# Two projection units computed chunk by chunk, and a new split of projection pieces over the steps

### Which function is being tuned?

```python
h = x @ w_in                                   # (2048 x 1024) @ (1024 x 3080)
q, k, v, z, b, a, c_q, c_kv, k_r = jnp.split(h, IN_SPLITS, axis=-1)
qkv = jax.nn.silu(causal_dwconv(jnp.concatenate([q, k, v], -1), conv_w))
...
beta = jax.nn.sigmoid(b)
g = -jnp.exp(a_log) * jax.nn.softplus(a + dt_bias)
o_gdn = gated_delta_rule(q, k, v, g, beta)     # chunked: triangular solve, then a scan over the state
...
o_mla = mla_attention(q_nope, q_rope, k_nope, k_rope, v_m)
x = layer_norm(ALPHA * x + concat([o_gdn, o_mla]) @ w_out, ln1_g, ln1_b)
gate, up = jnp.split(x @ w_gate_up, 2, axis=-1)
x = layer_norm(ALPHA * x + (silu(gate) * up) @ w_down, ln2_g, ln2_b)
return x + jax.nn.sigmoid(x @ w_ple_gate) * (p_i @ w_ple)
```

### What was edited?

The last two units of the first block (9 and 10) take their pieces in turns, chunk by chunk, in place of one after the other. The first three steps have 30, 30 and 26 pieces in place of 22 each, and the 178 that remain are spread over steps 3 to 11, 19 or 20 each. The number of pieces, the rings and the order of everything else in a step stay.

```diff
 LATE_PIECES = (18, 18, 18, 18, 16)
+FIRST_PIECES = (30, 30, 26)
...
     pieces = [(u, k) for u in range(len(units)) for k in range(KD)]
+    pair = KD * (N_FULL - 2)
+    pieces[pair:pair + 2 * KD] = [(N_FULL - 2 + j, k) for k in range(KD) for j in range(2)]
     steps = [(-1, N_FULL * KD)]
-    full = len(pieces) - N_FULL * KD - sum(LATE_PIECES)
-    steps += [(r, full * (r + 1) // LATE - full * r // LATE) for r in range(LATE)]
+    steps += list(enumerate(FIRST_PIECES))
+    full = len(pieces) - N_FULL * KD - sum(FIRST_PIECES) - sum(LATE_PIECES)
+    share = LATE - len(FIRST_PIECES)
+    steps += [(len(FIRST_PIECES) + r, full * (r + 1) // share - full * r // share) for r in range(share)]
     steps += [(LATE + i, count) for i, count in enumerate(LATE_PIECES)]
```

### Where does the old version spend its time?

One profiled execution on the slowest core, in us unless ns is written; L12 is line 12 of the kernel. 1 busy time (PEld: TensorE's weight loads), 2 busy tenths in 40 slices (PEclk: granted clock), 3 DMA queues, 4 the chain that ended last, 5 costly groups with the idle time before them and its releaser, 6 DMA issues. The chain is left out here.

```text
span 1036.7 us, 15343 instructions; the slowest of 8 cores (1025.0 to 1036.7 us)
## 1 busy us (share of the span) xinstructions
PE 902.8 (87%) x5434; PEld 774.8 (75%) x5434; DVE 639.2 (62%) x1251; ACT 481.7 (46%) x1037; POOL 273.5 (26%) x572
## 2 busy tenths in 40 slices
PE   5997959989999999999945657799879899999986
PEld 4786748778878888888932535688868899998875
DVE  4783668577876796778536673444437855555473
ACT  4474635555565555654146352332335644444331
POOL 4800464255544554575301230000000000000001
PEclk9998979999999999979956667999999999999999
DMA  7346122531232222322017303000009566666601
GB/s 210 113 118 180 53 56 75 166 98 55 77 116 86 75 75 50 104 61 78 6 30 196 94 1 143 1 1 1 1 3 332 184 185 182 197 210 188 198 21 41
DMA packets 53947, 105.11 MB, mean 101 GB/s; under 512 B 22508, under 2 KB 23788, under 8 KB 53488
## 3 DMA queue, kind: packets, MB, share of 16 engines
q1 hardware_dynamic: 53872, 104.13, 33.3%
HBM read 94.28 MB, written 9.83 MB: 100 GB/s over the span
## 5 line engine op out<-in xcount | busy, mean ns | idle before, releaser
L569 PE MATMUL pre_h<-pre_x_hi,pre_w_lo 128*128 128x512 f32 (+1 forms) x440 | 185.9, 423 | 19.1 <-DVE pre_w_lo L1019 10.7
L571 PE MATMUL pre_h<-pre_x_hi,pre_w_hi 128*128 128x512 f32 (+1 forms) x440 | 166.0, 377 | 0.0
L570 PE MATMUL pre_h<-pre_x_lo,pre_w_hi 128*128 128x512 f32 (+1 forms) x440 | 165.3, 376 | 0.0
L2296 DVE TENSOR_TENSOR tail_w_lo<-early_w_raw,tail_w_hi 128x1024 fp32r<-128x1024 f32 x84 | 101.6, 1223 | 60.9 <-ACT tail_w_hi L2215 60.9
L2215 ACT ACTIVATE tail_w_hi<-early_w_raw 128x1024 fp32r<-128x1024 f32 x84 | 87.6, 1056 | 58.1 <-PE tail_low_ps L2157 29.7
L569 PEld LDWEIGHTS pre_h<-pre_x_hi,pre_w_lo 128*128 128x128 f32 x440 | 85.3, 194 | 38.0 <-DVE pre_w_lo L1019 11.5
L1019 DVE TENSOR_TENSOR pre_w_lo<-pre_w_raw,pre_w_hi 128x1024 fp32r<-128x1024 f32 x55 | 73.0, 1329 | 64.5 <-ACT pre_w_hi L795 64.5
L2155 PE MATMUL tail_low_ps<-tail_xT_hi,tail_w_lo 128*128 128x256 f32 x352 | 100.5, 285 | 1.2 <-DVE tail_xT_lo L2349 1.2
L2156 PE MATMUL tail_low_ps<-tail_xT_lo,tail_w_hi 128*128 128x256 f32 x352 | 100.3, 285 | 0.0
L2157 PE MATMUL tail_low_ps<-tail_xT_hi,tail_w_hi 128*128 128x256 f32 x352 | 100.3, 285 | 0.0
L571 PEld LDWEIGHTS pre_h<-pre_x_hi,pre_w_hi 128*128 128x128 f32 x440 | 85.0, 193 | 15.6
(11 more groups left out here) (344 smaller groups left out, 2064.0 us busy)
## 6 DMA issues: line engine op xcount, KB each, us to landing
early_w_raw<-w_tail SPq DMA_DIRECT2D x84, 512.0 KB, 4.2
pre_w_raw<-w_in SPq DMA_DIRECT2D x55, 512.0 KB, 4.4
pre_x_raw<-xT SPq DMA_DIRECT2D x32, 256.0 KB, 5.7
scratch_blocks_L<-pre_L SPq DMA_DIRECT2D x12, 256.0 KB, 2.4
scratch_hT<-pre_lat_out SPq DMA_DIRECT2D x8, 256.0 KB, 6.0
lat_kv<-scratch_hT SPq DMA_DIRECT2D x4, 512.0 KB, 7.9
tail_affine<-affine SPq DMA_DIRECT2D x2, 1024.0 KB, 9.2
lat_w_raw<-w_uq SPq DMA_DIRECT2D x3, 512.0 KB, 7.3
```

The source lines that it names most:

```text
L569: pe.matmul(acc, w_lo[:, slot, ws], x_hi[:, k, cols], start=(k == 0), stop=False)
L570: pe.matmul(acc, w_hi[:, slot, ws], x_lo[:, k, cols], start=False, stop=False)
L571: op = pe.matmul(acc, w_hi[:, slot, ws], x_hi[:, k, cols], start=False, stop=(k == KD - 1))
L2296: dve.tensor_tensor(w_lo[:, u % RING], w_raw[:, u % RAW], w_hi[:, u % RING].bitcast(F32), ALU.subtract).then_inc(w_lo_done, 1)
```

### What were the times without the change?

| what | us |
|---|---|
| median of 3 runs | 1041.51 (1038.38 to 1041.59) |
| the profiled execution | 1038.43 |
| its span on the slowest core (5) | 1036.7 |
| TensorE busy in the span | 902.8 (87%) |
| VectorE busy | 639.2 (62%) |
| ScalarE busy | 481.7 (46%) |
| GpSimd busy | 273.5 (26%) |

### Did it help?

The edit cost 0.53% of the run time.

The changed kernel takes 1046.42 us (median of 9 runs), the kernel before 1041.25 us; the ratio is 1.0053, with a 95% interval of 1.0037 to 1.0070. It is slower by half a per cent. The profiled execution has a span of 1044.4 us on its slowest core (core 2; before, core 5 with 1036.7 us).

The account below looks back on a forecast made before the run. TensorE was taken to bound the kernel, so time is won only where it stands still: -7 us at the first solve, +1 at the switch to block 1, +1 in later steps, some 5 us faster: 1036 us, range 1029 to 1042.

Parts of the forecast that it names:

- TensorE bounds the middle steps: Middle steps: TensorE busy 25.00 of 25 us; nine later steps lose 20 pieces, 13.6 us, with 1 us lost to new waits.
- Nothing else changes when pieces move: Moving pieces between steps: an unstated assumption; the forecast gave no term for the switch to block 2.
- the wait for U goes, and 4 to 5 us of the wait for Z stay: First solve: the 4.85 us wait for U vanishes; of 6.59 us for Z, 4 to 5 us stay as VectorE's backlog.
- U comes some 6 us later: Chain from step 0 to U: later by 7 added pieces, about 5 us, plus 1 us from the switch.
- Interleaving loses about 1 us: Switch to block 1: unit 11 needs unit 9's bank, so TensorE starts near 85, before worth 83.9; about 1 us lost.
- The first load, taken to land near 82.7 us: Switch to block 1: chunks freed some 5 us earlier, estimated 2.5 us for the loads, landing near 82.7 instead of 85.24.
- The gain up to the first solve, 7 us less 1 us: Up to the first solve: about 7 us gained on its waits, about 1 us lost at the switch to block 1.
- a way there, ending at 1046 us: Slower case, chance 0.11: late bank stalls TensorE over 7 us, step 0 chain moves too, shorter later steps wait on VectorE.

### Why was the prediction wrong?

The prediction was 1036 us, faster by 5 us; measured were 1046.42 us against 1041.25 us, slower by 0.53% (0.37 to 0.70%). **The main cause is the new split of the pieces, not the interleaving.** The split alone took 1049.75 us, 1.0062 (1.0027 to 1.0098) of the kernel before; the interleaving of units 9 and 10 alone 0.9986 (0.9947 to 1.0025).

Where the split loses is read from a marker, the start of TensorE's matmul over tile m's gates, which comes once in each step m. A piece is 0.68 us of TensorE. The split takes 19 pieces, 12.9 us, out of the steps between the markers of tiles 3 and 12, and this stretch gets only 6.7 us shorter, while the early steps get 12.1 us longer up to tile 3. The difference, 5.4 us, is the loss.

Point by point:

- *TensorE bounds the middle steps (busy 25.00 of 25 us), so the nine later steps give back nearly all of 13.6 us; 1 us is lost to new waits.* This is the step that failed. That an engine is never idle with 22 pieces a step does not say how far the step shrinks with 20. 6.2 us were lost between tiles 3 and 12: TensorE stood still there for 7.6 us, before for 3.4 us, and the rest lies in slower matmuls, at a mean granted clock of 0.985 in place of 1.000. It waited for VectorE, in the solve (5.8 us in place of 2.3 us) and in the update of the state (1.7 in place of 0.9 us). Two kernels with 30, 30 and 28 pieces in the first steps bear this out. With eight steps of 22 behind them and one of none, TensorE had at most 0.5 us idle from one tile to the next between tiles 4 and 11, and by tile 10 this kernel was 7.8 us ahead at equal work of the one with 19 or 20 in each of the nine; part of that may be that the switch to block 3 is back on a step boundary. The step left with no piece then took its own time: from tile 10 to 12 it had 15.0 us less work than the kernel before and was 7.1 us shorter (41.5 against 48.6 us). Both ways a piece taken out gave back about half.
- *Nothing else changes when pieces move.* This was not said but assumed, and 4.0 us were lost from tile 2 to 3. With 22 pieces a step block 1 ended with step 3 exactly (88 + 4 x 22 = 176). With 30, 30 and 26 it ends two pieces into step 3, and five loads of x chunks for block 2 stand in the DMA queue behind loads that wait 3.5 us for a store. TensorE stood still for 3.19 us and got a lower clock (0.86 and 0.80 in the 20 us from 180 us on). With two pieces more in step 2 it was busy throughout that stretch. The trace shows the price of the wait for the store: everything behind it on that queue is held for 3.5 us. The Trainium skill, page "DMA: Bandwidth & Descriptors", section "Two DMAs through the same engine are not ordered", asks for just such a wait of the issuing engine when a load reads what an earlier store wrote. The two pieces more brought tile 3 forward by 3.4 us and tile 12 by 0.4 us, so this is not a loss that stands by itself.
- *At the first solve TensorE waits for U and for Z, two matrices that VectorE writes; the wait for U goes, and 4 to 5 us of the wait for Z stay.* The first half was right. The second was mis-sized: Z was waited for 10.77 us (10.5 to 12.1 us on the eight cores), against 6.59 us for Z and 4.85 us for U before. The added pieces end one unit more ahead of Z, and each unit brings VectorE a weight split and a convolution, and ScalarE and the DMA queue their part: from U to Z it took 13.7 us in place of 9.0 us. With Z made ahead of that backlog the changed kernel took 1041.84 us, 1.0002 (0.9962 to 1.0042) of the kernel before. The same edit to the kernel before gave 0.9985 (0.9944 to 1.0025), so even without this wait the split does not pay.
- *U comes some 6 us later.* It came 1.1 us later (median over the cores, 133.5 against 132.4 us).
- *Interleaving loses about 1 us, since unit 11 must wait for the PSUM bank that unit 9 leaves behind chunks 4 to 6.* The order was right: TensorE started at 84.72 us, after that copy at 84.04 us. The sign was wrong. The first load, taken to land near 82.7 us, landed at 80.47 us, 2.7 us after its issue, before 7.8 us, and the wait shrank from 6.14 to 3.46 us. Not seen ahead was the order on the DMA queue: in the kernel before two 256 KB stores went out ahead of the loads, with the interleaving they go out behind the first four. With the interleaving alone TensorE stood still 1.8 us less up to tile 0 (4.1 against 5.9 us); by the first solve most of this was waited for again, and at tiles 2 and 12 it neither lost nor won (149.8 against 149.9 us, 416.5 against 416.6 us).
- *The gain up to the first solve, 7 us less 1 us.* Measured were 4.8 us (8.1 us later with 12.9 us more work done at tile 2): near by luck, from terms that were each wrong.

The prediction gave slower a chance of 0.11 and named a way there, ending at 1046 us: the late bank stalls TensorE for over 7 us, the chain from step 0 moves with it, and the shorter later steps wait on VectorE. Only the last of the three came. The stall was 3.46 us and U 1.1 us late, so that 1046 us was hit is luck too.

The three losses of the split, at Z, at the switch to block 2 and in the thin steps, do not add up: Z made early gives back 5.3 of the 5.4 us by itself, and taking the late switch, or the late switch and the thin steps, away as well gives no more. Why is open: every kernel with Z made early, the kernel before among them, reaches tile 12 at 416.7 to 417.0 us, where the kernel before as it was has 416.6 us.

### What carries over to other kernels?

Before work is moved from one step to another, ask what a step costs without it: a step where TensorE is busy all the time can still be held by its chains after a tenth of its work is gone, and here it gave back half of what was taken out. Work moved in front of a wait brings its own splits, copies and loads along, on the engine that the wait is for; count those, as the wait moves with them. And in-order queues make the place of a transition against the step's other transfers part of the schedule: a count per step that happened to end a block with a step was worth a stop of 3 us, though later waits took the gain back here.

### What did the runs show of the hardware?

The four chunk loads of 256 KB at the first switch, the same in both kernels, began to land 2.7 us after the first issue in one (77.79 to 80.47 us, core 2) and 7.8 us in the other (77.43 to 85.24 us, core 5 before). In the slower case two stores of 256 KB had been issued on the same queue 3.9 and 3.2 us ahead of the loads, in the faster one they were issued behind them; no run moved the stores alone.

TensorE ran no matmul for 10.8 us up to 150.39 us. In the two stretches of 10 us from 140 us on the granted clock was 0.64 and 0.67, means that mix the two levels of 1.2 and 2.4 GHz, and in the next one, in which TensorE was busy for all 10 us, it was 1.00, the upper level.
